# A two-layer decoder trunk with 64 experts per layer: the 18 first expert tiles of each layer are issued in another order, each behind waits of its own

**Profile.** One profiled execution on the slowest core, in us unless ns is written; L12 is line 12 of the kernel. 1 busy time (PEld: TensorE's weight loads), 2 busy tenths in 40 slices (PEclk: granted clock), 3 DMA queues, 4 the chain that ended last, 5 costly groups with the idle time before them and its releaser, 6 DMA issues.

```text
span 1409.7 us, 33006 instructions
## 1 busy us (share of the span) xinstructions
PE 1322.3 (94%) x12029; PEld 867.5 (62%) x12030; DVE 549.9 (39%) x1226; ACT 448.4 (32%) x891; POOL 219.1 (16%) x684
## 2 busy tenths in 40 slices
PE   4899889999999999899799999899999999999996
PEld 2888675556455554545599898756555555555553
DVE  2665683323233232322634365643332233232334
ACT  3444542222122222212544454612222222222222
POOL 8200101111111111111100000011111111111110
PEclk9999999999999999999999999999999999999999
DMA  9998978999999999999996344669999999999995
GB/s 354 341 358 320 405 308 332 420 421 422 422 422 422 422 422 422 421 422 421 381 351 223 134 150 150 239 264 420 421 421 423 421 421 422 421 423 421 423 422 215
DMA packets 113978, 516.07 MB, mean 366 GB/s; under 512 B 10280, under 2 KB 47264, under 8 KB 64000
## 3 DMA queue, kind: packets, MB, share of 16 engines
q1 hardware_dynamic: 109920, 509.64, 90.2%
q0 software_dynamic: 3296, 3.50, 1.0%
q10 hardware_dynamic: 704, 2.10, 0.4%
HBM read 514.11 MB, written 1.09 MB: 365 GB/s over the span
## 4 chain that ended last, share of the span: by engine, by line
PE 67%; DMA 9%; SPq 8%; DVE 6%; ACT 5%; issue 3%; ACTq 1%; DVEq 0%
PE bank L967 17%; PE bank L1149 15%; PE bank L1170 7%; PE bank L1152 7%; PE bank L1084 6%; DMA ring<-in_exp_w_dram 6%; PE bank L1125 5%; PE bank L1176 3%; SPq L352 3%; SPq L346 3%; DMA mods<-in_exp_w_dram 2%; PE bank L941 2%; SPq L355 2%; DMA ring<-in_da_w_in_dram 2%; DVE arena L1613 1%
## 5 line engine op out<-in xcount | busy, mean ns | idle before, releaser
L1149 PE MATMUL bank<-ring,arena 128*64 128x512 f32 x768 | 178.6, 605 | 9.7 <-DMA ring<-in_exp_w_dram 9.7
L1125 PEld LDWEIGHTS bank<-arena 128*128 128x128 bf16 x3264 | 142.1, 98 | 55.5 <-issue 55.0
L1084 PE MATMUL bank<-arena_r 128*128 128x512 f32 x560 | 161.3, 418 | 3.0 <-DVE arena_r L1625 3.0
L1625 DVE TENSOR_TENSOR arena_r<-bank,arena_r 128x512 fp32r<-128x512 f32 x136 | 94.0, 691 | 154.1 <-ACT arena_r L743 154.1
L1125 PE MATMUL bank<-arena 128*128 128x64 bf16 (+1 forms) x3264 | 151.8, 207 | 0.0
L736 ACT ACTIVATE arena<-bank 128x256 f32<-128x256 f32 (+1 forms) x68 | 22.6, 332 | 387.3 <-PE bank L1149 270.1
L743 ACT CAST arena_r<-bank 128x512 fp32r<-128x512 f32 x136 | 79.6, 586 | 189.5 <-PE bank L1170 124.8
L554 POOL TENSOR_TENSOR arena<-arena,pass_base 128x2 f32 x136 | 23.4, 195 | 743.5 <-PE bank L1136 729.6
L1084 PEld LDWEIGHTS bank<-arena_r 128*128 128x128 f32 x560 | 94.6, 188 | 60.1 <-issue 47.4
L967 PE MATMUL bank<-HH_r,ring_r 128*128 128x256 f32 x448 | 127.5, 285 | 0.0
L1149 PEld LDWEIGHTS bank<-ring,arena 128*64 128x64 f32 x768 | 56.5, 139 | 111.3 <-issue 110.8
(11 more groups left out here) (277 smaller groups left out, 2159.7 us busy)
## 6 DMA issues: line engine op xcount, KB each, us to landing
ring<-in_exp_w_dram SPq DMA_DIRECT2D x264, 1024.0 KB, 24.1
ring<-in_ada_w_dram SPq DMA_DIRECT2D x48, 1024.0 KB, 12.2
HH<-in_exp_w_dram SPq DMA_DIRECT2D x40, 1024.0 KB, 21.1
mods<-in_exp_w_dram SPq DMA_DIRECT2D x40, 1024.0 KB, 25.1
arena<-in_exp_w_dram SPq DMA_DIRECT2D x40, 1024.0 KB, 25.2
ring<-in_ret_w_in_dram SPq DMA_DIRECT2D x24, 1024.0 KB, 11.9
ring<-in_da_w_in_dram SPq DMA_DIRECT2D x12, 1024.0 KB, 14.8
ring<-in_ret_w_out_dram SPq DMA_DIRECT2D x8, 1024.0 KB, 4.9
```

Source lines behind the costliest of these rows:

```text
L1084: ins = nc.tensor.matmul(banks[4 + NH * tc + hf][:, :], S[:, P * tc:P * tc + P], y[:, r, 512 * hf:512 * hf + 512], start=False, stop=(last ...
L1125: ins = nc.tensor.matmul(banks[2 - 2 * half][:, P * kk:P * kk + 2 * W], parts[:, tc, r, P * (4 * half + kk):P * (4 * half + kk + 1)], Pg[: ...
L1149: ins = nc.tensor.matmul(banks[1][W * i:W * i + W, :], xg[:, k, W * i:W * i + W], w13[j][:, k, :, :], start=(k == 0), stop=(k == KD - 1))
L1625: nc.vector.tensor_tensor(y[:, 1, 512 * hf:512 * hf + 512], banks[hf][:, :], y[:, 0, 512 * hf:512 * hf + 512], ALU.subtract).then_inc(u[f" ...
```

**Timings so far.**

- time, median of 3: 1413.87 us (1413.78 to 1418.2)
- span of the profiled execution: 1409.7 us
- PE busy: 1322.3 us (94%)
- DVE / ACT / POOL busy: 549.9 / 448.4 / 219.1 us
- moved by DMA: 516.07 MB, mean 366 GB/s
- `ring<-in_exp_w_dram`: 264 issues of 1024 KB, 24.1 us from issue to landing
- chain that ended last, by engine: PE 67%, DMA 9%, SPq 8%, DVE 6%, ACT 5%, issue 3%
- layer 0: shared up products end, in the chain: 210.4 us
- layer 0: shared down products, in the chain: 215.1 to 222.3 us
- layer 0: first up products of the expert loop, in the chain: 225.1 to 232.1 us

**Reference program.**

```python
for i in range(2):
    h = rmsnorm(x, norm_mix[i]) * (1 + sc_a) + sh_a
    x = x + g_a * mixer_i(h)                        # w_in, w_out
    h = rmsnorm(x, norm_ffn[i]) * (1 + sc_f) + sh_f
    x = x + g_f * moe(h)
# moe: router scores of h, top 8 of 64 experts per token (4 of 8 groups)
#   routed: for each expert e:  y += ((silu(h @ w1[e]) * (h @ w3[e])) @ w2[e]) * weight
#   shared: (silu(h @ s_w1) * (h @ s_w3)) @ s_w2    # w1, w3: 1024x256, w2: 256x1024
```

**Change tried.** The load loop of SyncE now ends with the last tile in front of the experts (the pad). The 18 first expert tiles are issued by a new function. Ring tiles 0 to 7 keep their order and waits; tile 11, whose slot held nothing (the pad), comes right behind them. Then the third buffer's tile 3 (upper part of `mods`) is issued once `x_new` says that the residual has its mixer part, its tiles 2, 1 and 4 once `sh_up` says that the shared up products are done, and only then ring tiles 8 and 9, which wait for their slots. The third buffer's tile 0 follows behind `parts_ready`, then ring tile 10, and its tile 5 behind `sh_down` and `weights_ready`. `route_ready` is waited for after all 18 and before the loop. The same is done in both layers. Nothing that is computed changes.

```diff
--- before.py
+++ after.py
@@ -369,9 +369,32 @@
                 if t in (0, 4):
                     sp.wait_ge(U[l]["up_done" if t == 0 else "down1"], sp.snap(units[l], min_val=1, max_val=255))
 
+            def behind_the_mixer(l):
+                def first_buffers(ts):
+                    for t in ts:
+                        n = MOE0[l] + t
+                        if order[n - RING][0] != "pad":
+                            sp.wait_ge(tiles_used, sum(order[i][0] != "expert" for i in range(n - RING + 1)))
+                        load_expert(l, t // 6, t % 6, (2 * (t // 6), 2 * (t // 6) + 1))
+
+                first_buffers((0, 1, 2, 3, 4, 5, 6, 7, 11))
+                sp.wait_ge(x_new, 4 * l + 2)
+                load_expert(l, 2, 3, (4, 5))
+                sp.wait_ge(sh_up, l + 1)
+                for t in (2, 1, 4):
+                    load_expert(l, 2, t, (4, 5))
+                first_buffers((8, 9))
+                sp.wait_ge(parts_ready, l + 1)
+                load_expert(l, 2, 0, (4, 5))
+                first_buffers((10,))
+                sp.wait_ge(sh_down, l + 1)
+                sp.wait_ge(weights_ready, l + 1)
+                load_expert(l, 2, 5, (4, 5))
+                sp.wait_ge(route_ready, l + 1)
+
             at = 0
             for l in range(DEPTH):
-                for n in range(at, MOE0[l] + RING):
+                for n in range(at, MOE0[l]):
                     m = n - RING
                     if m >= 0 and order[m][0] == "expert":
                         pair_used(l - 1, (n - at) % 6, PAIRS - 2 + (n - at) // 6)
@@ -379,20 +402,8 @@
                         continue
                     if m >= 0 and order[m][0] != "expert":
                         sp.wait_ge(tiles_used, sum(order[i][0] != "expert" for i in range(m + 1)))
-                    if n < MOE0[l]:
-                        load(n, tile_src(order[n]))
-                    else:
-                        t = n - MOE0[l]
-                        load_expert(l, t // 6, t % 6, (2 * (t // 6), 2 * (t // 6) + 1))
-
-                sp.wait_ge(sh_up, l + 1)
-                sp.wait_ge(parts_ready, l + 1)
-                sp.wait_ge(route_ready, l + 1)
-                for t in range(6):
-                    if t == 5:
-                        sp.wait_ge(sh_down, l + 1)
-                        sp.wait_ge(weights_ready, l + 1)
-                    load_expert(l, 2, t, (4, 5))
+                    load(n, tile_src(order[n]))
+                behind_the_mixer(l)
                 sp.reg_mov(units[l], 0)
                 with sp.Fori(0, PAIRS // 3 - 1) as it:
                     for buf in range(3):
```

**Outcome.** Change in run time: -0.46%.

| | before | changed |
|---|---|---|
| time, median of 6 | 1413.82 us | 1407.03 us |
| all runs | 1411.39 to 1418.2 | 1406.56 to 1408.09 |
| ratio | | 0.9954, 95% interval 0.9939 to 0.9969 |
| span of the profiled execution | 1409.7 us | 1405.3 us |

The kernel is faster by 6.8 us by the medians; the interval of the ratio is 4.4 to 8.6 us. Forecast were 1404.0 us and a range of 1400.5 to 1408.5.

The account below looks back on a forecast made before the run. Layer 0's expert loop was taken as bound by transfers at its last waits, with TensorE setting the pace in layer 1. A stream 9.9 us earlier gave 1413.9 - 9.9 = 1404.0 us, range 1400.5 to 1408.5.

Parts of the forecast that it names:

- Layer 0's loop is bound by the stream at its last waits: Layer 0's expert loop: transfers never pause after its start, so an earlier stream moves the last TensorE wait equally.
- The stream is 9.9 us ahead: Before layer 0's loop: 18 tiles in by 230.3 us, tile 18 waits until 232.3 instead of 242.2, gaining 9.9 us.
- Some 3.5 us of waits stay: Layer 0's loop: of TensorE's 13.4 us of listed tile waits, 9.9 us go and some 3.5 us are left.
- Everything behind moves along: Behind layer 0's loop: it ends 9.9 us earlier and the mixer behind it moves along.
- Layer 1 gives nothing: Layer 1's loop: no tile wait listed, TensorE sets the pace, so earlier tiles bring nothing there.
- The way to no gain: Expert loop: extra-pass experts hold buffers, the stream runs dry, lead lost, time stays 1413 us; within 0.3% given 0.08.

**Why the prediction was right in its direction and too high in its gain.**

The main cause: the faster time is an earlier weight stream in front of layer 0's expert loop. That loop, of 192 tiles of 1 MB, is bound by the transfers at its end. Before the change the stream paused while the shared expert was computed (a DMA share of 0.05 from 210 to 215 us). With the change the last stop of TensorE for a tile ends 8.3 us earlier, counted from the loop's first up products, and layer 1's loop follows layer 0's 713.1 - 706.4 = 6.7 us sooner; the medians differ by 6.8 us. With the new order in layer 0 alone the kernel took 1405.3 us, with the same distances; in layer 1 alone it took 1414.1, no change. Three leads of the stream moved that last stop by nearly as much. Worked out from the issue times and the tiles still to issue they were 5.0 us (two tiles moved into the pause), 8.7 us (the changed kernel) and 9.9 us (four tiles moved); the stop moved by 4.8, 8.3 and 9.9 us.

The forecast gain of 9.9 us became 6.7 between the loops of the two profiles, and 6.8 by the medians, in two steps: 1.6 us were lost in front of the loop, where the shared up products end later than was assumed, and 1.6 us behind its last stop, 1.3 of them by a lower clock, for which the forecast had no term. The range had room for both.

Point by point:

- **Layer 0's loop is bound by the stream at its last waits, so a lead counts one for one: right.** The steps that stop are 29.8 us apart (622.90 to 652.72 us), which is 12 tiles at 2.49 us, whether the wait listed in them is 0.9 or 2.6 us. The Trainium skill, on the page "Perfetto Trace Analysis" (section "Roofline"), says that one active core on trn2 is bounded by its 16 DMA engines at about 435 GB/s in sum; the trace agrees, with 421 to 422 GB/s in every window of 60 us and more of the loop.
- **The stream is 9.9 us ahead: wrong, it was about 8.7, and the last stop moved by 8.3.** The failed step was the time at which the shared up products end and eight tiles are left to issue, put at 210.4 us from the chain of waits. At 210.4 the chain leaves TensorE for VectorE's routing work, while TensorE computes on. The last quarter of the up products ends at 213.6 (TensorE then sat idle for 1.5 us until the shared down products at 215.1), and the tile that waits for it was issued at 213.6 (216.05 in a profile that runs 2.4 us late). The sum is then 213.6 + 8 x 2.49 = 233.5 us for the last of the 18 tiles. That is 1.2 us behind the first pair's up products at 232.3, so they no longer set the limit, and the lead is 242.2 - 233.5 = 8.7 us. The data moved up to the same point of the loop gives 8.7 us too. The remaining 0.4 us to the 8.3 of the stop is hardly more than the 0.3 by which two kernels with the same order in layer 0 differ. The profile of before already had the sign: SyncE stood at ring tile 8 until 213.7 us (the forecast read 214.5, the end of the row), on a slot that ScalarE gives back right behind the same products. A kernel that issues two of these tiles as soon as the first of the two shared up weights is used had its last stop the full 9.9 us earlier and took 1404.4 us.
- **Some 3.5 us of waits stay: wrong, 9.6 us of listed waits stayed, and their price is higher still.** The subtraction 13.4 - 9.9 took the listed idle time for the whole loss. A step that stops comes 29.83 us after the one before and an undisturbed one 26.17, so the stop costs 3.66 us, of which the profile lists only 0.9 to 2.6 as a wait. About 1.05 us is the slower going of the matmuls around it: with two or with four tiles moved, the two products in front of the last stop and the 30 behind it take 1.07 + 7.07 us, where undisturbed all 32 take 7.09. The rest is a lower clock behind some stops, after which the next wait is listed shorter. With the stream made 1/6 lighter (half of each w2 tile left out) no stop was left, and layer 1's loop followed layer 0's 17.4 us sooner than in the changed kernel (689.0 against 706.4). So about 17.4 us were still to be had, not 3.5, and the 13.4 us of before stood for about 24 us (713.1 - 689.0).
- **Everything behind moves along: nearly.** Between the last stop and layer 1's loop 281.1 us passed instead of 279.5. Most of that is the granted clock. In the changed kernel TensorE sat idle for the 2.6 us of the stop, and the granted clock behind it was at its lower level, 1.2 instead of 2.4 GHz, from about 652.7 to 655 us (0.50 in the windows 653:654 and 654:655), so that the up products behind it took 8.4 us instead of 7.07; before, the last stop happened to be one of 0.9 us with no such stretch. The row of the window 650:655, whose 0.70 is a mean that takes in the stop:

```profile
650.00:655.00 5.00, 2.39 (x7) 0.87 (x8) 0.60 (x4) 0.00 (x0) 1.68 (x5) 0.70 1.01 415
```

- **Layer 1 gives nothing: right.** No wait for a tile is listed in its loop, its stretch took 471.6 us before and 471.5 after, and the change there alone had a ratio of 1.0003.
- **The way to no gain, buffers held by experts with a second pass: it didn't come about in layer 0.** The DMA share stayed at 1.01 to 1.02 from 240 us to the last stop, even with the longest lead.

What isn't settled: the medians of the changed kernel and of the one with layer 0 alone are 1.8 us apart with the same distances in their profiles. The stages in front of the loop differ by up to 3.5 us from profile to profile (225.0 to 228.6 us). That difference is there by 145 us, where no kernel differs, and its cause was not looked for. That the new order in layer 1 costs something that the profiles don't show isn't excluded, though alone it changed the time by no more than its interval (ratio 0.999 to 1.0016).

**What to carry to other kernels.**

Where a loop streams weights near both limits, look in front of it: here each microsecond of transfer moved into the pause ahead of the loop came back at its end (4.8, 8.3 and 9.9 us for leads of 5.0, 8.7 and 9.9), up to the point where the first refill waits for the first computation. In layer 1, where TensorE sets the pace, the same order brought nothing. To size it, follow the stream (tiles still to issue, times the time of one) and take the release from the waiting queue's own issue times, and the start of an issue rather than the end of its row; the chain of waits tells when the critical work left an engine, not when that engine was done. And read the price of a wait from the distance between equal steps with and without it, not from the idle time listed.

**What the runs showed that was not expected.**

A stop for a tile cost 3.66 us per step of 26.17 us, with 0.9 to 2.6 us of it listed as a wait. Behind some stops of 2.6 us the granted clock was at its lower level for a while (0.50 from 653 to 655 us in the changed kernel, its up products 8.4 instead of 7.07 us; in the kernel before 8.7 us behind the stop at 628.8), behind others of the same length it was not: with two or with four tiles early the last stop was also one of 2.6 us, and the same products took 7.07 us. As long as the stream sets the pace, such a stretch inside the loop costs nothing, since the next tile comes no sooner: the stop that followed the slow stretch at 628.8 us came 29.81 us later, as the others do, with 0.9 us listed instead of 2.6. Behind the last stop it costs its full 1.3 us.
